# Second LayerNorm of a hybrid encoder layer: work moved between ScalarE, VectorE and GpSimd, last down-projection tiles reordered, last store in halves

### What is the reference?

```python
def layer_norm(x, w, b):
    mu = xf.mean(-1, keepdims=True)
    var = jnp.square(xf - mu).mean(-1, keepdims=True)
    return ((xf - mu) * lax.rsqrt(var + LN_EPS) * w + b).astype(x.dtype)

def post_block(x, mix, w_out, ln1_w, ln1_b, w_up, w_down, ln2_w, ln2_b):
    x = layer_norm(ALPHA * x + jnp.einsum('btm,md->btd', mix, w_out), ln1_w, ln1_b)
    h = jnp.square(jax.nn.relu(jnp.einsum('btd,df->btf', x, w_up)))          # D_MODEL 1024 -> D_FF 4096
    return layer_norm(ALPHA * x + jnp.einsum('btf,fd->btd', h, w_down), ln2_w, ln2_b)
```

### What does the change do?

The reciprocal deviation is no longer a chain of GpSimd operations: ScalarE takes `Sqrt` of the variance and VectorE the reciprocal and the shift. GpSimd multiplies all tiles but the last by the weights; VectorE adds the bias from a copy of it in PSUM banks 0 and 1, two tiles later. The last tile uses both vectors from PSUM (weights in banks 2 and 3 after the last relu). Of unit 18 the fourth tile's down-projection comes after the last up-projection. In the last three tiles GpSimd adds one and a half biases, and the last store is made in halves.

```diff
-UNIT_SEQ += [("down", NU - 2), ("up", NU - 1), ("down", NU - 1)]
+UNIT_SEQ += [("down", NU - 2), ("up", NU - 1), ("rest", NU - 2), ("down", NU - 1)]
+
+
+def tiles_now(kind, u):
+
+    n = len(parts(u))
+    if kind == "rest":
+        return range(n - 1, n)
+    return range(n - 1) if u == NU - 2 else range(n)
...
+            def y_deviation(u, ti):
+                t = parts(u)[ti]
+                rs, k = rows_y(t), y_index(t)
+                act.wait_ge(v_st2, k + 1)
+                act.activation(ysd[rs, k:k + 1], ylmv[rs, k, 1:2], AF.Sqrt, bias=yeps[rs, :]).then_inc(a_sd, 1)
+
             def y_normalise(u, ti):
                 t = parts(u)[ti]
-                rs = rows_y(t)
-                act.wait_ge(g_rs2, (u - 15) + 1 if u < NU - 1 else 5 + ti)
-                act.activation(yacc[rs, t, :], yacc[rs, t, :], AF.Identity, bias=nmr4[rs, ti:ti + 1],
-                               scale=lrs4[rs, ti:ti + 1]).then_inc(a_n2, 1)
+                rs, k = rows_y(t), y_index(t)
+                act.wait_ge(v_nmr, k + 1)
+                act.activation(yacc[rs, t, :], yacc[rs, t, :], AF.Identity, bias=ynmr[rs, k:k + 1],
+                               scale=yrs[rs, k:k + 1]).then_inc(a_n2, 1)
+
+            def y_both(u, ti):
+                y_deviation(u, ti)
+                y_normalise(u, ti)
+
+            def ln2_to_psum(src, banks, done):
+                for hf in range(2):
+                    act.copy(PB[banks[hf]][:, :], src[:, hf * 512:(hf + 1) * 512]).then_inc(done, 1)
...
-                    if u in (17, 18) and fc % 2 == 1 and fc // 2 < len(parts(u - 2)):
-                        y_normalise(u - 2, fc // 2)
-                    if u == NU - 1 and fc % 2 == 1:
-                        y_normalise(NU - 2, fc // 2)
+                    late = (u - 2, len(parts(u - 2)) - 1) if 17 <= u < NU - 1 else (NU - 2, 2) if u == NU - 1 else None
+                    if late and fc == 1:
+                        y_deviation(*late)
+                    if late and fc == 3:
+                        y_normalise(*late)
+                if u == 14:
+                    act.wait_ge(g_yeps, 1)
+                    act.wait_ge(d_ln2, 32)
+                    ln2_to_psum(lnb_b, (0, 1), a_lnb)
+                if 16 <= u < NU - 1:
+                    for ti in range(len(parts(u - 1)) - 1):
+                        y_both(u - 1, ti)
                 if u == NU - 2:
-                    for ti in range(len(parts(NU - 3))):
-                        y_normalise(NU - 3, ti)
-            for ti in range(2):
-                y_normalise(NU - 1, ti)
+                    y_both(NU - 3, 2)
+                    y_both(NU - 2, 0)
+                    y_both(NU - 2, 1)
+            act.wait_ge(a_hr, 8 * NU)
+            ln2_to_psum(lnw_b, (2, 3), a_lnw)
+            y_both(NU - 2, 3)
+            y_both(NU - 1, 0)
+            y_both(NU - 1, 1)
+            y_deviation(NU - 1, 2)
...
+            def y_half(u, ti, hf):
                 t = parts(u)[ti]
-                rs, b = rows_y(t), u % 5
-                if u < 5:
+                rs = rows_y(t)
+                n = DN0[u] + 2 * ti + hf
+                if u < 5 and hf == 0:
                     dve.wait_ge(a_x1bf, X1_ORDER.index(t) + 1)
                     if t == NTP:
                         dve.wait_ge(d_xc, 32)
-                for hf in range(2):
-                    n = DN0[u] + 2 * ti + hf
...
+                dve.wait_ge(p_dn, n + 1)
+                if u >= 5:
+                    dve.wait_ge(v_yadd, DN0[u - 5] + 2 * ti + hf + 1)
+                ysl = yacc[rs, t, hf * 512:(hf + 1) * 512]
...
+            def y_half_stats(u, ti, hf):
                 t = parts(u)[ti]
                 rs, k = rows_y(t), y_index(t)
-                dve.wait_ge(v_yadd, DN0[u] + 2 * ti + 2)
-                if ti == 0 and u >= 16:
-                    dve.wait_ge(g_rs2, u - 15)
+                dve.wait_ge(v_yadd, DN0[u] + 2 * ti + hf + 1)
+                dve.bn_stats(ylst[rs, k, hf, :], yacc[rs, t, hf * 512:(hf + 1) * 512]).then_inc(v_lst2, 1)
+
+            def y_variance(u, ti):
+                t = parts(u)[ti]
+                rs, k = rows_y(t), y_index(t)
+                dve.wait_ge(v_lst2, 2 * k + 2)
+                dve.bn_aggr(ylmv[rs, k, :], ylst[rs, k, :, :]).then_inc(v_st2, 1)
+
+            def y_rstd(u, ti):
+                t = parts(u)[ti]
+                rs, k = rows_y(t), y_index(t)
+                dve.wait_ge(a_sd, k + 1)
+                dve.reciprocal(yrs[rs, k:k + 1], ysd[rs, k:k + 1]).then_inc(v_rs, 1)
+
+            def y_shift(u, ti):
+                t = parts(u)[ti]
+                rs, k = rows_y(t), y_index(t)
+                dve.wait_ge(v_rs, k + 1)
+                dve.tensor_scalar(ynmr[rs, k:k + 1], ylmv[rs, k, 0:1], yrs[rs, k:k + 1], -1.0, op0=ALU.mult,
+                                  op1=ALU.mult).then_inc(v_nmr, 1)
+
+            def y_bias(k, halves=(0, 1)):
+                t = Y_ORDER[k]
+                rs = rows_y(t)
+                dve.wait_ge(a_lnb, 2)
+                dve.wait_ge(g_w2, k + 1)
+                for hf in halves:
+                    ysl = yacc[rs, t, hf * 512:(hf + 1) * 512]
+                    TT(ysl, ysl, PB[hf][rs, :], op=ALU.add).then_inc(v_y, 1)
+
+            def y_tile(u, ti):
+                k = y_index(parts(u)[ti])
                 for hf in range(2):
-                    ins = dve.bn_stats(lst4[rs, ti, hf, :], yacc[rs, t, hf * 512:(hf + 1) * 512])
-                ins.then_inc(v_lst2, 1)
...
+                    y_half(u, ti, hf)
+                    y_half_stats(u, ti, hf)
+                y_variance(u, ti)
+                if k >= 2:
+                    y_bias(k - 2)
+                y_rstd(u, ti)
+                y_shift(u, ti)
+
+            def y_last():
+                u, ti, k = NU - 1, 2, NT - 1
                 t = parts(u)[ti]
-                rs = rows_y(t)
-                dve.wait_ge(a_n2, y_index(t) + 1)
...
+                y_half(u, ti, 0)
+                y_half_stats(u, ti, 0)
+                y_bias(k - 2, (1,))
+                y_half(u, ti, 1)
+                y_half_stats(u, ti, 1)
+                y_variance(u, ti)
+                y = [yacc[:, t, 0:512], yacc[:, t, 512:1024]]
+                dve.wait_ge(a_lnw, 2)
+                dve.wait_ge(v_st2, k + 1)
+                for hf in range(2):
+                    dve.scalar_tensor_tensor(y[hf], y[hf], ylmv[:, k, 0:1], PB[2 + hf][:, :], op0=ALU.subtract,
+                                             op1=ALU.mult).then_inc(v_w2, 1)
+                y_rstd(u, ti)
+                dve.wait_ge(v_rs, k + 1)
+                for hf in range(2):
+                    dve.wait_ge(v_w2, hf + 1)
+                    dve.scalar_tensor_tensor(y[hf], y[hf], yrs[:, k:k + 1], PB[hf][:, :], op0=ALU.mult, op1=ALU.add).then_inc(v_y, 1)
...
-                if kind == "up" and u in (17, 18):
-                    for ti in range(len(parts(u - 2))):
...
+                if kind == "up":
+                    continue
+                for ti in tiles_now(kind, u):
+                    if u < 15:
+                        y_half(u, ti, 0)
+                        y_half(u, ti, 1)
+                    elif u < NU - 1 or ti < 2:
+                        y_tile(u, ti)
+                    else:
+                        y_last()
...
-            n_e = [0]
-
...
+            def y_weight(k):
+                t = Y_ORDER[k]
+                rs = rows_y(t)
+                if k == 0:
+                    pool.wait_ge(d_ln2, 32)
+                pool.wait_ge(a_n2, k + 1)
+                TT(yacc[rs, t, :], yacc[rs, t, :], lnw_b[rs, :], op=ALU.mult).then_inc(g_w2, 1)
+                if t == NTP:
+                    pool.wait_ge(g_w2, k + 1)
+
+            def y_bias(k, cs):
+                t = Y_ORDER[k]
+                pool.wait_ge(g_w2, k + 1)
+                TT(yacc[:, t, cs], yacc[:, t, cs], lnb_b[:, cs], op=ALU.add).then_inc(g_y, 1)
+
+            def first_k(u):
 
                 return sum(len(parts(v)) for v in range(15, u))
 
             ln_rstd(NS - 2)
             ln_rstd(NS - 1)
             pool.wait_ge(s_ph2, 1)
+            pool.memset(yeps[:, :], LN_EPS).then_inc(g_yeps, 1)
             for u in range(2, NU):
                 for fc in range(8):
                     square(u, fc)
                             load_up(grp, i)
                         else:
                             load_down(grp, i - 4)
-                    if u in (17, 18) and fc == 0:
-                        y_rstd(0, len(parts(u - 2)), y_before(u - 1), y_before(u - 2))
...
+                    if 17 <= u < NU - 1 and fc == 1:
+                        y_weight(first_k(u - 1) - 1)
+                    if u == NU - 1 and fc == 1:
+                        y_weight(first_k(u) - 2)
+                if 16 <= u < NU - 1:
+                    for k in range(first_k(u - 1), first_k(u) - 1):
+                        y_weight(k)
+                if u == NU - 2:
```

(117 more changed lines are left out.)

### Where does the old version spend its time?

One profiled execution on the slowest core, in us unless ns is written; L12 is line 12 of the kernel. 1 busy time (PEld: TensorE's weight loads), 2 busy tenths in 40 slices (PEclk: granted clock), 3 DMA queues, 4 the chain that ended last, 5 costly groups with the idle time before them and its releaser, 6 DMA issues.

```text
span 891.5 us, 14284 instructions; the slowest of 8 cores (876.1 to 891.5 us)
## 1 busy us (share of the span) xinstructions
PE 750.5 (84%) x4240; PEld 369.3 (41%) x4304; DVE 404.2 (45%) x955; ACT 268.3 (30%) x591; POOL 427.6 (48%) x504
## 2 busy tenths in 40 slices
PE   1354699888899886698889999999999999989873
PEld 0121244444444443253435555454544455444331
DVE  0113478877788887314102212112121121577875
ACT  0111735554555554231331111121211112133131
POOL 6312256766577578561754243432434323256464
PEclk9668899999999999699999999999999999999987
DMA  8999836556776649931388034400245100021121
GB/s 113 163 214 166 170 75 138 111 118 128 151 124 115 143 90 102 128 68 36 48 125 130 19 48 61 66 17 1 26 57 82 27 1 1 1 78 72 47 111 79
DMA packets 145962, 76.82 MB, mean 86 GB/s; under 512 B 107936, under 2 KB 135616, under 8 KB 145888
## 3 DMA queue, kind: packets, MB, share of 16 engines
q1 hardware_dynamic: 116240, 48.41, 26.9%
q0 software_dynamic: 29648, 27.50, 21.8%
HBM read 64.16 MB, written 9.47 MB: 83 GB/s over the span
## 4 chain that ended last, share of the span: by engine, by line
PE 50%; SPq 12%; DMA 11%; DVE 10%; issue 8%; POOL 6%; ACT 3%; DVEq 0%; POOLq 0%; ACTq 0%
PE pb L648 22%; PE pb L630 22%; DMA WA<-w_in 5%; DMA xT<-xb 3%; PE pb L576 3%; PE pb L401 3%; SPq L1567 2%; SPq L1554 2%; SPq L1537 2%; DVE lst L1113 2%; SPq L1540 1%; DVE yacc L1104 1%; DMA swaT<-o_sb 1%; DMA x1T<-x1bf 1%; DVE lst L1083 1%
## 5 line engine op out<-in xcount | busy, mean ns | idle before, releaser
L1433 POOL TENSOR_TENSOR hT<-hr 128x384 bf16<-128x384 bf16 (+2 forms) x160 | 156.8, 986 | 250.6 <-ACT hr L822 249.7
L401 PE MATMUL pb<-WA,xT 128*128 128x512 bf16 (+3 forms) x785 | 184.7, 381 | 57.5 <-DMA xT<-xb 29.8
L630 PE MATMUL pb<-x1T,WA 128*128 128x384 bf16 (+2 forms) x1114 | 206.4, 345 | 15.1 <-ACT hr L822 13.3
L822 ACT ACTIVATE hr<-pb 128x384 bf16<-128x384 f32 (+2 forms) x160 | 82.2, 516 | 336.1 <-PE pb L630 320.3
L1104 DVE TENSOR_TENSOR yacc<-yacc,pb 128x512 f32<-128x512 f32 (+1 forms) x102 | 69.2, 686 | 199.4 <-PE pb L648 199.3
L630 PEld LDWEIGHTS pb<-x1T,WA 128*128 128x128 bf16 x1120 | 109.9, 99 | 109.4 <-issue 25.5
L401 PEld LDWEIGHTS pb<-WA,xT 128*128 128x128 bf16 (+1 forms) x816 | 79.1, 103 | 137.4 <-issue 73.8
L648 PE MATMUL pb<-WB,hT 128*128 128x512 bf16 (+1 forms) x533 | 121.4, 387 | 5.9 <-DVE yacc L1104 3.5
L648 PE MATMUL pb<-WA,hT 128*128 128x512 bf16 (+1 forms) x532 | 117.5, 379 | 0.6
L648 PEld LDWEIGHTS pb<-WB,hT 128*128 128x128 bf16 (+1 forms) x544 | 53.6, 99 | 72.6 <-issue 12.5
L648 PEld LDWEIGHTS pb<-WA,hT 128*128 128x128 bf16 (+1 forms) x544 | 53.0, 98 | 63.9 <-issue 0.8
(11 more groups left out here) (142 smaller groups left out, 741.6 us busy)
## 6 DMA issues: line engine op xcount, KB each, us to landing
yacc<-xp SPq DMA_DIRECT2D x16, 512.0 KB, 4.0
y_p<-yacc SPq DMA_DIRECT2D x16, 512.0 KB, 2.7
WA<-w_up POOLq DMA_DIRECT2D x14, 512.0 KB, 7.6
WA<-w_in POOLq DMA_DIRECT2D x5, 1024.0 KB, 29.7
WA<-w_down POOLq DMA_DIRECT2D x8, 512.0 KB, 6.2
WB<-w_down POOLq DMA_DIRECT2D x8, 512.0 KB, 5.5
yacc<-w_out POOLq DMA_DIRECT2D x1, 2048.0 KB, 49.0
yacc<-w_out POOLq DMA_DIRECT2D x2, 1024.0 KB, 58.2
```

The lines of the kernel that those rows point to most:

```text
L401: ins = pe.matmul(PB[BANK[name]][0:R, 0:c1 - c0], lhsT=xT[s % 2][:, kc, 0:R], rhs=w_in_sb(name)[:, kc, :], start=(kc == 0), stop=(kc == 7))
L630: ins = pe.matmul(PB[up_bank(fc)][:, 0:ncol], lhsT=wup(bi, fc // 2)[:, kc, fc % 2 * 128:fc % 2 * 128 + 128], rhs=x1T[b][:, kc, :], start=( ...
L822: act.activation(hr[n % 2][:, 0:ncol], PB[up_bank(fc)][:, 0:ncol], AF.Relu).then_inc(a_hr, 1)
L1433: TT(hT[u % 2][:, fc, 0:ncol], hr[n % 2][:, 0:ncol], hr[n % 2][:, 0:ncol], op=ALU.mult).then_inc(g_hT, 1)
```

### What were the times without the change?

| | before |
|---|---|
| times of 3 runs | 887.73, 892.84, 938.84 us, median 892.84 |
| profiled execution, slowest core (core 4) | span 891.5 us (cores 876.1 to 891.5) |
| busy: TensorE, VectorE, ScalarE, GpSimd | 750.5, 404.2, 268.3, 427.6 us |
| mean granted TensorE clock, core 4 | 0.939 |
| GpSimd squares `hT<-hr` | 160, 986 ns each |
| ScalarE relu `hr<-pb` | 160, 516 ns each |
| VectorE multiply / bias of the units 15 to 18 (L1126 / L1149), alone | about 1.23 us each |
| TensorE, 16 matmuls of one tile's down-projection at the full clock, near 798 us | 3.61 us |

### What was expected?

It took TensorE's relu stalls in the last up-projection and the tail behind its last matmul to bind. From 892.8 us it took 5 for the tail and 2.5 for the postponed tile: about 885 us, range 877 to 893.

### Faster or slower?

About level: a run takes 0.43% more time than it did.

The changed kernel takes 895.07 us (median of 20 runs), the kernel before 891.83 us: the ratio is 1.0043, 95% interval [1.0025, 1.006]. It is slower by 0.4%, which lies within 2%. The forecast was 885 us, with a range of 877 to 893.

A forecast was written before the change was run, and what follows sets the result against it.

The forecast's parts named there:

- Stalls there of much the old size, moved: Up-projections: GpSimd's in-order multiplies of 2.33 us each delay squares, so TensorE stalls about as much as before, elsewhere.
- its way to the other side: Last three up-projections: GpSimd's multiply behind square two holds squares three to eight, 2 to 4 us each; clock falls; 899 us.
- 2 to 3 us gained by the postponed tile: One down-projection tile moved behind the last up-projection lets GpSimd catch up on squares, gaining 2 to 3 us.
- A tail of 10 to 11 us, a gain near 5: Behind TensorE's last matmul: last stats, normalise, GpSimd weight and bias, then store take 10 to 11 us, against about 15.6.
- VectorE's lag: Last tiles: VectorE needs near 4.5 us per tile against TensorE's 3.6, so last stats come about 2 us behind TensorE.
- The store, priced at 2.7 us: End of the tail: the store takes about 2.7 us after normalise 1.3, GpSimd weight 2.3 and bias 2.3.
- The GpSimd chain for the reciprocal deviation taken away, tile work in halves: Second LayerNorm: the four-step GpSimd rstd chain goes and tile work is split into halves; no separate gain was given.
- The table load that Sqrt needs costs about 1.3 us once, mostly hidden: ScalarE: Sqrt needs one table load of about 1.3 us, mostly hidden behind other work.

### Why the forecast missed: the up-projections paid for what the end gained

Measured was 0.4% slower (ratio 1.0043), forecast a gain of 8 us. **The main cause is the place of one GpSimd instruction.** In each of the last three up-projections one tile of an earlier block is still to be multiplied by the LayerNorm weights, and the change puts that multiply behind the second square of eight, in a list that GpSimd works in order. There GpSimd waits for ScalarE's normalise (1.98 us in unit 17), then multiplies for 2.3 us, and so holds up two squares whose data is ready. TensorE waits for what follows from them (3.37, 2.68 and 3.16 us on core 5) and runs part of the matmuls behind at half clock. With that multiply moved behind the eighth square, and nothing else but two waits of GpSimd for its own earlier work added, the ratio to the kernel before went from 1.0043 to 0.9865, about 16 us.

Step by step:

- *"Stalls there of much the old size, moved"*: this is the step that failed. TensorE's waits for relus in the last 140 us rose from 9.1 to 16.3 us, and the three up-projections together took 13.2 us longer on the core that was read. The mechanism stood in the prediction as its way to the other side, with 2 to 4 us in each of three up-projections and a falling clock, at a total of 899 us; but the sum left it out. The before trace gave the multiply's length, and the diff its place; walking one up-projection in order (relu four, normalise, multiply, square three, relu five) from those rows would have given the wait.
- *"2 to 3 us gained by the postponed tile"*: wrong in sign. With the tile put back ahead of the last up-projection and all else kept, the kernel took 7.0 us less (ratio 0.9965). Ahead, its 16 matmuls fill the time in which ScalarE still waits to normalise a tile before its first relu, and that wait of TensorE is 0.52 us; postponed, they leave a wait of 4.41 us, with 32 matmuls of 7.04 us behind it instead of 5.36, and VectorE one tile more at the end. Whether postponing still costs once the multiply is moved was not tried.
- *"A tail of 10 to 11 us, a gain near 5"*: right in kind, too large. On core 5 it is 13.8 us against 16.0, a gain of 2.2. The term most mis-sized is VectorE's lag: the last statistics were put about 2 us behind TensorE and ended 6.2 us behind its last matmul, since a tile costs VectorE about 4.8 us there and TensorE 3.5, and four tiles follow one another. From there the sum had 5.9 us of normalise, GpSimd weight and GpSimd bias; but the change gives the last tile to VectorE, whose steps took 3.5 us. The store, priced at 2.7 us without a row, took 4.1. With the bias of three late tiles all but left out, VectorE's last addition started 2.8 us behind the last matmul instead of 4.7, and the tail was 11.6 us.
- *The GpSimd chain for the reciprocal deviation taken away, tile work in halves*: the sum had no term for what this gives back in the down-projections. TensorE's waits there fell from 4.9 to 0.2 us, and the ten tiles around the last up-projection took 35.1 instead of 39.0 us. That the chain's removal did this is not shown: VectorE's multiplies by the weights went at the same time, and its additions and statistics come in another order.
- *"The table load that Sqrt needs costs about 1.3 us once, mostly hidden"*: the load took 1.283 us, once, in unit 15's down-projection, where TensorE waited for nothing; that much held. Whether its delay of VectorE, which waited 1.77 us for that first Sqrt, reached unit 17 was not tried. The Trainium skill, "ScalarE: Activation LUTs", section "Table sets: the hidden batching unit", says that tables come as sets and that relu, copy and identity are filler in each; the trace agrees, as relus, normalises and Sqrt alternate here with a single further load.

The clock made each wait dearer. In units 17 and 18, 16 matmuls took 5.28 and 5.30 us behind the waits of 3.37 and 2.68 us, and 2.76 and 3.62 us once the waits were gone; the stretch's mean granted clock went from 0.84 to 1.00 in unit 17. This part differs from core to core: behind the same wait of 2.68 us the 16 matmuls took 5.30 us on two cores and 3.61 us on two others, and the time from unit 15's down-projection to the end was 133.4 and 133.3 us on the former, 130.6 and 130.9 us on the latter. The Trainium skill, "TensorE: Matmul & The Clock Gate", section "What's actually happening", has the array's clock at half or full according to what TensorE did of late; the rows agree in the two levels: 5.28 us behind a wait, mostly at 1.2 GHz, and 2.76 us at 2.4 GHz.

Together the two faults of order, GpSimd's and ScalarE's, cost more than the whole loss: with the multiply moved and, in each up-projection, one normalise put behind the second relu and its multiply behind the eighth square, still with the postponed tile, the ratio was 0.9791 [0.9755, 0.9827], a gain of 2.1%. What share of that comes from work taken off VectorE, and what from the halves, was not separated.

### What carries over to other kernels?

When work is handed to an engine that feeds TensorE, price its place in that engine's list before its length: an instruction that waits for another engine holds up everything behind it, ready or not, and the time to count is from the end of the last item ahead of it to its own end (here 4.3 us for a multiply of 2.3). Walk one round of the loop in order with durations from the rows, and look at every stage that has the new instruction, not only at the last. A matmul group between a late producer and its consumer can be worth more than its length, here 7.0 us for a tile of 3.6, part of it by the clock that it keeps up; and an engine that needs more for a tile than TensorE falls behind by the difference with every tile that stands last.

### What did the hardware show that was not expected?

In these traces VectorE and GpSimd slow each other where VectorE reads two inputs from SBUF, and not where it reads one from PSUM. Before, a VectorE multiply of 128x1024 with both inputs in SBUF took 1.23 us alone and 1.84 us beside GpSimd's squares (core 5, at 842.81 us), and a square of 0.82 us took 1.59 us beside it (at 843.75 us). Here is VectorE's bias from PSUM with a GpSimd multiply of 2.35 us running from 835.58 to 837.93, both on core 5 of the changed kernel:

```profile
835.58 2.35 POOL L1478 TENSOR_TENSOR yacc<-yacc,lnw_b 128x1024 f32<-128x1024 f32 x1 [2.42 <-ACT yacc L845]
...
837.20 1.28 DVE L1175 TENSOR_TENSOR yacc<-yacc,pb 128x512 f32<-128x512 f32 x2
```

They overlap for 0.7 us, and neither is longer than alone: the two halves take 1.28 us here and 1.28 us at 860.76 us, where GpSimd stands idle, and all 16 of GpSimd's multiplies in the changed kernel take 2.33 to 2.36 us. The squares' mean over the kernel fell from 986 to 880 ns (core 4). The Trainium skill, "SBUF — State Buffer", section "Who interferes with whom", says that a VectorE instruction with two SBUF inputs contends with a GpSimd instruction that reads SBUF, and that one with a single SBUF input, outside the modes that use two ports, doesn't; the traces agree.

With the last store in halves the way from the last arithmetic to the end was not shorter: VectorE's last instruction ended at 878.9 us and the span at 883.0, 4.1 us, where the single store before took 3.0 us (873.1 to 876.1). The two issues take 1.20 us together and stand behind the second-last tile's store, which GpSimd's bias held until 878.3 us, so halves and that neighbour are mixed in the 4.1 us. What halves save was not tried alone.
